# Feed-forwards with one classical up group of eleven instead of two

## The edit

Group 1 becomes a fast group in all four feed-forwards. The two sets of weight buffers keep their order by counting from the first fast group. Features move from u = 3 to 6 (unit u of the first two groups) to u = 2 and 3 and, for t4, behind the classical group. GpSimd's four sums of `features_raw` wait for the low weights of units 1, 2, 3, 3 instead of 3, 4, 5, 5.

```diff
--- before.py
+++ after.py
@@ -505,7 +505,7 @@
 
 
 FAST = ("ffn_a", "ffn_b", "ffn_c", "ffn_d")
-PLAIN_GROUPS = 2
+PLAIN_GROUPS = 1
 MORE_RAW = 6
 FAST_SPL = 3
 
@@ -528,7 +528,7 @@
 
 
 def fast_slot(g, name):
-    return ("chain", "third", "a11", "a12", "a22").index(name) + (0 if g % 2 else 5)
+    return ("chain", "third", "a11", "a12", "a22").index(name) + (5 if (g - PLAIN_GROUPS) % 2 == 0 else 0)
 
 
 def sum_signal(g, name):
@@ -1285,7 +1285,9 @@
     for g, product in fast_order():
         u, (_, feature, role) = K.unit[tag, g, product], PRODUCTS[product]
         bank, opens = fast_bank(tag, g, role), product in OPENING
-        if g < PLAIN_GROUPS + 2:
+        if g < 2:
+            tensor_ffn_banks(K, tag, g)
+        elif g < PLAIN_GROUPS + 2:
             emptied(g - 2)
         elif opens:
             pe.wait_ge(*fast_freed(K, tag, g - 2, role))
@@ -2084,8 +2086,7 @@
             K.act.wait_ge(*K["x_new"].at((before, kt)))
             K.nc.scalar.activation(K.features_raw[:, kt, :], K.xT[:, kt, :], ACT.Copy, scale=K.plain_gain[before][:, kt:kt + 1]) \
                 .then_inc(*K["h_high"].up((tag, "raw", kt)))
-    if u >= 4:
-        name = ("t1", "t3", "t2", "t4")[u - 4]
+    for name in ((), (), ("t1",), ("t3", "t2"), ("t4",))[u]:
         K.act.wait_ge(*K["feature_made"].at((tag, name)))
         K.nc.scalar.activation(K.feat[name][:, :, 0, :], K.feat_raw[name][:, :, 1, :], ACT.Copy).then_inc(*K["h_high"].up((tag, name)))
 
@@ -2116,6 +2117,8 @@
     for n, (g, product) in enumerate(order):
         if 0 < n < len(order) + SPL - 3:
             scalar_split(K, first + n + 3)
+        if n == 1:
+            scalar_features(K, tag, 4)
         if product == "p1":
             act.wait_ge(*K["unit_multiplied"].at(first + n))
             if g > PLAIN_GROUPS:
@@ -2977,8 +2980,8 @@
 
     nc, dve, raw = K.nc, K.dve, K.features_raw
     early, late = slice(0, 256), slice(256, 512)
-    if u in (3, 4):
-        for kt in range(4 * u - 12, 4 * u - 8):
+    if u in (2, 3):
+        for kt in range(4 * u - 8, 4 * u - 4):
             dve.wait_ge(*feature_raw(K, tag, kt))
 
     def made(name, a, b):
@@ -2987,16 +2990,15 @@
     def low(name):
         vector_feature_low(K, tag, name)
 
-    if u == 3:
+    if u == 2:
         made("t1", raw[:, 0:4, early], raw[:, 0:4, late])
-    elif u == 4:
+    elif u == 3:
+        low("t1")
         made("t3", raw[:, 0:4, late], raw[:, 4:8, late])
-        low("t1")
-    elif u == 5:
         dve.wait_ge(*K["feature_made"].at((tag, "t3")))
         made("t2", raw[:, 0:4, early], K.feat_raw["t3"][:, :, 1, :])
         low("t3")
-    elif u == 6:
+    elif u == 4:
         dve.wait_ge(*K["feature_made"].at((tag, "t2")))
         made("t4", raw[:, 4:8, early], K.feat_raw["t2"][:, :, 1, :])
         low("t2")
@@ -3143,6 +3145,7 @@
             nc.vector.tensor_tensor(K.hid_lo[:, 2 * g + j, :], cb[j], hi.bitcast(F32), ALU.subtract) \
                 .then_inc(*K["hid_low"].up((tag, g, j)))
     if tag in FAST:
+        vector_features(K, tag, 4)
         vector_fast_up(K, tag, conv)
     down, order = K.unit[tag, "down"], norm_order(tag)
     if tag == "ffn_c":
@@ -3550,7 +3553,7 @@
     K.pool.wait_ge(*K["h_low"].at((tag, KD - 1)))
     for j in range(4):
         two = slice(2 * j, 2 * j + 2)
-        K.pool.wait_ge(*K["w_low"].at(K.unit[tag, 0] + min(j + 3, 5)))
+        K.pool.wait_ge(*K["w_low"].at(K.unit[tag, 0] + min(j + 1, 3)))
         K.nc.gpsimd.tensor_tensor(K.features_raw[:, two, :], K.h_hi[:, two, :].bitcast(F32), K.h_lo[:, two, :].bitcast(F32), ALU.add) \
             .then_inc(*K["pool_sum"].up((tag, "raw", j)))
```

## The program it belongs to

```python
def conv_ffn(h, w_up, conv_w, conv_b, w_down):
    a, v = jnp.split(h @ w_up, 2, axis=-1)      # 1024 -> 2 * 2816
    a = causal_conv_of_3(a, conv_w) + conv_b
    return (jax.nn.silu(a) * v) @ w_down

def swiglu(x, w_gate, w_up, w_down):
    return (jax.nn.silu(x @ w_gate) * (x @ w_up)) @ w_down
...
x = x + g2 * conv_ffn(hffn, ...)                # ffn_a and ffn_b
x = x + 0.5 * swiglu(rms_norm(x, ...), ...)     # ffn_c and ffn_d
```

## Where the time went without the edit

| | us |
|---|---|
| median of three runs | 2281.41 |
| the profiled execution's own time | 2283.93 |
| its span | 2282.6 |
| TensorE matmul busy | 2245.2 (98%) |
| VectorE busy | 1647.3 (72%) |
| ScalarE busy | 1053.6 (46%) |
| GpSimd busy | 642.4 (28%) |
| one ScalarE weight rounding `w_hi`, mean | 1.047 |
| one GpSimd weight sum (L3580), mean | 2.481 |
| the accumulating DMA, issue to landing, median of 72 | 7.7 |
| one VectorE feature difference or low half, 128x1024 | 1.22 |
| ffn_a: first matmul, first matmul of p5 | 335.1, 379.8 |
| ffn_b: first matmul, first matmul of p5 | 1017.6, 1062.5 |
| ffn_c: first matmul of p5 | 1413.0 |
| ffn_d: first matmul of p5 | 1972.7 |

### One profiled run, no edit

The page is one execution under the profiler, slowest core; times in us unless marked ns, Lnnn a source line. Parts: engine busy times, 40 slices in busy tenths (PEclk is TensorE's granted clock), DMA queues, the critical chain, the costliest instruction groups (busy, mean ns, idle before and its releaser), DMA issues.

```text
span 2282.6 us, 34945 instructions
## 1 busy us (share of the span) xinstructions
PE 2245.2 (98%) x14205; PEld 1951.2 (85%) x14205; DVE 1647.3 (72%) x2169; ACT 1053.6 (46%) x1524; POOL 642.4 (28%) x569
## 2 busy tenths in 40 slices
PE   8999999999999999999999999999999999999999
PEld 7888778999887867778999888999887868899987
DVE  6778667888775457547888567999456974788844
ACT  4412634555334458734555356444345363544432
POOL 1310313332212048604332011332011960233200
PEclk9999999999999999999999999999999999999999
DMA  8754156774863210027774536774233202787322
GB/s 266 242 193 142 57 166 181 180 185 111 285 195 103 73 57 1 1 74 194 177 179 109 169 98 168 189 181 118 94 101 93 88 24 83 186 193 179 99 93 83
DMA packets 239712, 308.69 MB, mean 135 GB/s; under 512 B 14451, under 2 KB 183831, under 8 KB 239297
## 3 DMA queue, kind: packets, MB, share of 16 engines
q1 hardware_dynamic: 188224, 223.86, 30.6%
q0 software_dynamic: 51024, 82.42, 17.5%
q10 hardware_dynamic: 304, 0.19, 0.0%
HBM read 302.23 MB, written 4.19 MB: 134 GB/s over the span
## 4 chain that ended last, share of the span: by engine, by line
PE 86%; DVE 9%; POOL 2%; ACT 2%; issue 1%; DMA 0%; ACTq 0%; DVEq 0%
PE ps L863 40%; PE ps L1304 10%; PE ps L1306 10%; PE ps L1305 10%; PE ps L1002 4%; DVE w_lo L2489 2%; DVE dsa_mask L3353 1%; PE ps L1430 1%; POOL nsa_p L3727 1%; PE ps L1446 1%; DVE small L3351 1%; PE ps L1051 1%; ACT w_hi L1755 1%; DVE h_lo L2648 1%; PE ps L1419 1%
## 5 line engine op out<-in xcount | busy, mean ns | idle before, releaser
L2489 DVE TENSOR_TENSOR w_lo<-w_raw,w_hi 128x1024 fp32r<-128x1024 f32 (+1 forms) x468 | 653.1, 1397 | 461.9 <-ACT w_hi L1755 460.7
L1755 ACT ACTIVATE w_hi<-w_raw 128x1024 fp32r<-128x1024 f32 (+1 forms) x474 | 496.1, 1047 | 987.5 <-PE ps L863 556.5
L1304 PE MATMUL ps<-feat_t,w_hi 128*128 128x256 f32 x1152 | 326.5, 283 | 3.1 <-DVE hid L3056 2.3
L1305 PE MATMUL ps<-feat_t,w_hi 128*128 128x256 f32 x1152 | 326.0, 283 | 0.0
L1306 PE MATMUL ps<-feat_t,w_lo 128*128 128x256 f32 x1152 | 326.0, 283 | 0.0
L3580 POOL TENSOR_TENSOR w_raw<-w_raw,w_raw 128x1024 f32<-128x1024 f32 x72 | 178.7, 2481 | 454.2 <-DVE w_lo L2489 454.2
L863 PE MATMUL ps<-h_hi,w_hi 128*128 128x512 f32 (+1 forms) x656 | 258.1, 393 | 3.8 <-DVE w_lo L2489 2.2
L863 PE MATMUL ps<-h_hi,w_lo 128*128 128x512 f32 (+1 forms) x656 | 255.5, 389 | 0.0
L863 PE MATMUL ps<-h_lo,w_hi 128*128 128x512 f32 (+1 forms) x656 | 255.4, 389 | 0.0
L1304 PE MATMUL ps<-h_hi,w_hi 128*128 128x256 f32 x864 | 245.0, 284 | 1.9 <-DVE w_lo L2489 1.9
L1305 PE MATMUL ps<-h_lo,w_hi 128*128 128x256 f32 x864 | 244.5, 283 | 0.0
(11 more groups left out here) (502 smaller groups left out, 4293.2 us busy)
## 6 DMA issues: line engine op xcount, KB each, us to landing
w_raw<-in_ffn_w_up SPq DMA_DIRECT2D x126, 512.0 KB, 6.4
w_raw<-in_ffn_w_down SPq DMA_DIRECT2D x176, 256.0 KB, 3.3
w_raw<-in_ffn_w_up POOLq DMA_DIRECT2D x72, 512.0 KB, 7.7
w_raw<-in_ffn_w_gate SPq DMA_DIRECT2D x54, 512.0 KB, 5.9
m_raw<-in_ada_w POOLq DMA_DIRECT2D x48, 512.0 KB, 4.9
w_raw<-in_hg_w_in SPq DMA_DIRECT2D x48, 256.0 KB, 3.2
m_acc<-in_ada_w POOLq DMA_DIRECT2D x24, 512.0 KB, 5.1
w_raw<-in_ffn_w_up SPq DMA_DIRECT2D x48, 256.0 KB, 3.1
```

Source lines behind the costliest of these rows:

```text
L1304: K.nc.tensor.matmul(out, hi[:, w], m_hi, start=opens and kt == f == 0, stop=False, skip_group_check=True)
L1305: K.nc.tensor.matmul(out, hi[:, w], m_lo, start=False, stop=False, skip_group_check=True)
L1755: K.nc.scalar.activation(K.half(K.hi(u), width), K.half(K.raw(u), width), ACT.Copy) \
L2489: K.nc.vector.tensor_tensor(K.half(K.lo(u), width), K.half(K.raw(u), width), hi, ALU.subtract) \
```

## A guess before measuring

TensorE was taken as the bound, busy for 22.40 of 22.40 us of the second classical group. The terms summed as 2281 - 7 + 33 + 14 + 11 = 2332 us; predicted 2331 us, from 2308 to 2348.

## Timing with the edit

The edit cost 2.8% of the run time.

The changed kernel takes 2345.53 us (median of four runs, 2343.7 to 2347.48) where the kernel before, also in four runs now, takes 2279.93 us: a ratio of 1.028, 95% interval 1.0268 to 1.0292, so 2.8% slower. The prediction was 2331 us, in a range of 2308 to 2348.

A forecast was written before the change was run, and what follows sets the result against it.

The forecast's parts named there:

- the shorter products: Groups turned from classical to fast: about 1.8 us less in each of four feed-forwards, 7 us in all.
- 33 us of waiting in ffn_a and ffn_b together: In ffn_a, 13 us idle ahead of p5 and another 3 to 4 ahead of p6; ffn_b alike; 33 us for both.
- 14 in ffn_c: In ffn_c later features precede t1's low half: p5, wanted at 1391, starts near 1403, p6 waits 2 more; 14 us.
- 11 in ffn_d: In ffn_d, the same wait as in ffn_c with one root less: 11 us.
- GpSimd's features ahead of the sums in ffn_a and ffn_b: In ffn_a four feature sums end at 355.3; only then are weight sums triggered, landing 6 to 8 us later; ffn_b alike.
- VectorE's order: In ffn_a t3, t2, the classical group's convolution and gating, and t4 precede t2's low half; p6 waits 3 to 4 us.
- near 370: Start of p5 in ffn_a, in us, instead of 357.4: 13 us of idle.
- another 3 to 4: Further wait in us of p6 in ffn_a, behind VectorE's work ahead of t2's low half.
- some 7: In ffn_a, us from the weight sums' landing to p5: splits of p5, p1 and p7 and t1's two halves.

## Looking back

### Why the prediction was right, and where its terms were off

The prediction said: the shorter products give 7 us, but the first fast product (p5) now has about 22 us of lead instead of about 45, and the preparation in program order doesn't fit; 33 us of waiting in ffn_a and ffn_b together, 14 in ffn_c, 11 in ffn_d, 2332 us in sum. Measured was 2345.53 us against 2279.93, 2.8% slower, and TensorE's waits for the feature halves alone are 53.1 us. The mechanism was right; several of its sizes were off, partly against each other.

- **The main cause** is the feature work, which had two classical groups beside it and now has one. With all feature work left out, and everything else of the change kept, the kernel took 2274.15 us: 71 us less than the changed kernel, and 0.22% less than the kernel before (0.11 to 0.32%). So the features are the whole of the loss. Program order carries a part of it: issuing the weight sums ahead of GpSimd's features gave back 13 to 15 us, in ffn_a and ffn_b, and putting VectorE's features ahead of its other work 16 us, most of it in ffn_c and ffn_d. They were not run together, and how much of the rest is order is not shown.
- **Shorter products, 7 us.** About right in size, but not as it was read. The two windows that it came from are 22.4 and 20.0 us wide, which would be 2.4 us and not the 1.8 that was said, and neither is the length of a group. A classical group takes 21.8 us and a fast group without waits 20.16, so 1.6 us, 6.5 us in four.
- **What was overlooked in the kernel before:** its first fast group, right behind the second classical one, took 22.2, 22.3, 22.1 and 21.5 us in the four feed-forwards and not 20.16, since TensorE waited for VectorE in it. The changed kernel has no waits behind p6, so these 7.5 us went as well. They are also why the kernel without feature work, 5 us below the one before, does not measure the shorter products alone. The group in ffn_a of the kernel before, by its window (TensorE busy for 20.88 of 22.22 us):

```profile
380.00:402.22 22.22, 20.88 (x169) 20.32 (x168) 21.44 (x22) 11.24 (x13) 7.84 (x5) 1.00 0.69 169
```

- **GpSimd's features ahead of the sums in ffn_a and ffn_b.** Right in place. Counted from the first matmul, the four sums ended after 22.1 us (forecast 20.2) and the summed weights landed after 28.3 (forecast 27 to 28). With the sums issued first the time fell by 13 to 15 us, to 2330.77.
- **VectorE's order.** Right: the low halves of the feature differences t1 and t2 end the waits in all four. With t1's low half made early alone, p5 began 2.4 us sooner in ffn_a and the fourth fast product (p6) when it had, and the time fell by only 2 to 3 us; with the classical group's convolution and gating also put behind the features it fell by 16 us, to 2329 us, some 4 us of it in ffn_a and ffn_b and 12 in ffn_c and ffn_d. What counts is not when p5 can start but when VectorE reaches t2's low half.
- **The terms that were mis-sized** make up the start of p6. In ffn_a it was to start 46.5 to 47.5 us after the first matmul ("near 370", three products, "another 3 to 4") and started after 50.8. GpSimd's four sums took 11.4 us instead of 9.6: one low half took 3.35 us beside the first of them, and the second waited behind it. The row from the landing to p5 took 9.1 us instead of "some 7". The difference t4 took 2.46 us instead of 1.2, while GpSimd summed weights. The idle time itself was forecast larger than it came out, 58 us beside 53.1, since TensorE came to its waits later: in ffn_a the classical group ended after 27.0 us instead of 22.3, and p5 ran slower.
- **Luck:** in ffn_a p6 started 3 to 4 us later than forecast, but the feed-forward grew by 15.5 us beside a forecast of 14.7 (16.5 less 1.8), since the overlooked 2 us in the kernel before stood against it. In all four the growth was 58.2 us beside a forecast of 51. That is 7 of the 14.5 us by which the time passed the forecast; the others lie between the profiled pair (59.5 us apart) and the medians (65.6 us apart), and no row explains them.
- **The clock, left out of the sum.** After the idle time the granted clock is 0.50, the lower of its two levels (1.2 GHz): p5 took 4.3 to 5.3 us instead of 2.88, and p6 4.3 to 4.5 instead of 2.97 in three of the four. The first is 7 us by the records and was hidden where it could be tested: in ffn_d, where matmuls on constants kept the clock at 1.00, p5 took 2.98 us and p6 began at the same distance, 45.6 us, as without them. The second, 4.2 us together, counts: in ffn_c, with the same filling, p6 began at the same distance, took 2.97 us instead of 4.36, and the next group began 1.5 us sooner.
- **Waits for the low halves of the weights, in the classical matmuls,** rose from 2.2 to 8.3 us. This was not forecast. Of the 6.1 us, 4.2 stand in the classical groups of ffn_a and ffn_b, where one wait grew from 0.64 to 2.73 and from 0.63 to 2.74 us: GpSimd's sums, paced ahead, ran into VectorE's splits, and in the kernel without features the two were 0.60 and 0.64 us again. The others stand in the down projections, and there also in the kernel without features.

How VectorE and GpSimd hold each other up is seen in the changed kernel's timelines of VectorE and of GpSimd, at the same moment:

```profile
342.70 4.47 DVE L2492 TENSOR_TENSOR w_lo<-w_raw,w_hi 128x1024 fp32r<-128x1024 f32 x2
```

```profile
342.60 2.36 POOL L3557 TENSOR_TENSOR features_raw<-h_hi,h_lo 128x1024 f32<-128x1024 f32 x1 [22.24 <-DVE h_lo L2651]
346.13 7.96 POOL L3557 TENSOR_TENSOR features_raw<-h_hi,h_lo 128x1024 f32<-128x1024 f32 x3 [1.17 <-DVE w_lo L2492]
```

Two low halves took 4.47 us together beside GpSimd's sum of 2.36; in the kernel before each took 1.23 us at this place. The Trainium skill states in "SBUF — State Buffer", section "SBUF: two separate sides", that the two engines share one port pair, as an exclusive lock, when a VectorE operation with two inputs in SBUF meets a GpSimd operation that reads it; by that rule VectorE, which started 0.10 us later, stands still for the rest of GpSimd's sum, and the trace agrees, with 3.35 us for the first low half and 4.47 us for both.

### What to carry to other kernels

Where a stage is replaced by a faster one that needs preparation, write down when the preparation starts (here the last `h_lo`) and walk it through each engine in program order up to the last operand that the new stage reads, not the first: an early operand moved forward gave 2 to 3 us, the row up to the late one gave 16. A stage that is dearer in arithmetic can be the cheaper one, if its length is the lead of what follows: a classical group costs 1.6 us more than a fast one and had been hiding about 16 us in each feed-forward ((58.2 + 6.5) / 4). And take the slow clock behind a gap as a cost only where no later wait absorbs it: the 7 us of p5 were absorbed where that was tested, the 4.2 us of p6 were not. Last, read the length of a stage from its first instruction to that of the next stage: a window of a chosen width gives its width.

### What was not expected of the hardware

The granted clock also fell behind short gaps. With matmuls filling the gap up to 1.94 us before p5 in ffn_b, the clock in the first 2 us of p5 was 0.59 and p5 took 4.46 us; gaps of 1.93 and 2.22 us ahead of p6 in ffn_a (with the sums issued first, and in the changed kernel) left p6 at 2.98 us both times, while 2.70 us in ffn_d was followed by a p6 of 4.46. In the changed kernel's classical groups a gap of 2.73 us was followed by a clock of 0.50 in ffn_a (from 347.4 to 350.8 us), and one of 2.74 us in ffn_b by 1.00 all through. So the length of the one gap did not tell whether the clock would fall. The windows around p5 of ffn_b in the kernel with the gap filled:

```profile
1064.00:1066.00 2.00, 0.07 (x1) 0.00 (x0) 2.00 (x3) 0.00 (x0) 0.00 (x0) 1.00 0.68 61
1066.00:1068.00 2.00, 1.99 (x10) 1.99 (x11) 1.97 (x2) 0.88 (x1) 0.00 (x0) 0.59 1.16 225
```
